# A decoder layer on eight cores: the gate projection ahead of a barrier, and two buffers for the GLA state

### What is the reference?

```python
h   = LayerNorm(concat(meta, x))
p   = h @ w_in      # columns: x_lru | g_lru | q | k | v | g_gla | a_lr
# RG-LRU part: conv, scan, times gelu(g_lru)
# GLA part, 4 heads, dk = 64, dv = 128:
log_a = log_sigmoid(a_lr @ al_w + al_b) / 16
S_new = exp(sum of log_a) * S + (k * decay)^T v     # recurrent over chunks
o     = within-chunk attention + (q * decay) S
y_gla = RMSNorm(o) * gn_g * silu(g_gla)
h = LayerNorm(alpha*h + concat(y_lru, y_gla) @ w_out)
h = LayerNorm(alpha*h + (silu(h @ wg) * (h @ wu)) @ wd)
```

### What was edited?

The five alpha-rank projections and the gate projection of the first head pair are recorded ahead of the barrier; the names `GG0`, `UB0` and `U0` of the LRU arrays are added to their writes, and the arrays in `big` are reordered so that they lie where those LRU arrays lay. Both head pairs' states are loaded right after the barrier, that of the second pair into `gb`, which held the scaled LayerNorm gains. The gains are loaded and scaled after both head pairs, ahead of the second barrier.

```diff
         S.dma("sp", osm_out, osm[:], reads=["osm"])
-        S.barrier()
-        O_BL, O_QK, O_KT, O_VT, O_SG, O_S0, O_X, O_KSV, O_SB = 0, 2096, 4192, 5280, 7456, 9552, 11600, 13696, 14464
+        O_BL, O_X, O_QK, O_SG, O_KT, O_VT, O_S0, O_KSV, O_SB = 0, 2104, 4208, 6312, 8416, 9504, 11680, 13728, 14496
...
-        S0 = big[:, O_S0:O_S0 + 2048].rearrange("p (j v) -> p j v", v=128)
+        S0s = [big[:, O_S0:O_S0 + 2048].rearrange("p (j v) -> p j v", v=128),
+               gb[:].rearrange("p a b -> p (a b)").rearrange("p (j v) -> p j v", v=128)]
+        S0keys = [["S0_0"], ["gb0", "gb1"]]
...
             proj_fm(WC, "wgu", 512, 16, hT, "hT", n, b)
...
-                 reads=["bank%d" % b], writes=["aT"])
-        for hp in range(2):
+                 reads=["bank%d" % b], writes=["aT", "GG0", "UB0"])
+
+        def gproj(hp, extra):
             for hl in range(2):
...
-                        reads=["bank%d" % b], writes=["sg"])
+                        reads=["bank%d" % b], writes=["sg"] + extra)
+
+        gproj(0, ["U0"])
+        S.barrier()
+        for hp in range(2):
+            for hl in range(2):
+                S.dma("sp", S0s[hp][64 * hl:64 * hl + 64, :, :],
+                      sg_in.rearrange("j h d v -> h d j v")[2 * hp + hl], writes=S0keys[hp])
+        for hp in range(2):
+            S0 = S0s[hp]
+            S0k = S0keys[hp]
+            if hp == 1:
+                gproj(1, [])
...
             if hp == 1:
                 S.dma("pool", ws[:], w_out.rearrange("(ko p) c -> p ko c", p=128), writes=["ws"])
-                load_gb(0, lng[0], ALPHA)
                 load_brow(0, lnb[0], ALPHA)
-                load_gb(1, lng[1], ALPHA)
                 load_brow(1, lnb[1], ALPHA)
-            for hl in range(2):
-                S.dma("sp", S0[64 * hl:64 * hl + 64, :, :],
-                      sg_in.rearrange("j h d v -> h d j v")[2 * hp + hl], writes=["S0"])
...
+        load_gb(0, lng[0], ALPHA)
+        load_gb(1, lng[1], ALPHA)
         S.barrier()
```

More of the change, by code:

```diff
@@ L724, in build_nc @@
                     out=S0v, in0=S0v, in1=ebs[:, 4 * n4:4 * n4 + 4].unsqueeze(2).to_broadcast([128, 4, 128]),
-                    op=ALU.mult), reads=["S0", "ebs"], writes=["S0"])
+                    op=ALU.mult), reads=S0k + ["ebs"], writes=S0k)
                 S.op("dve", lambda e, n4=n4, S0v=S0v: e.tensor_tensor(
                     out=S0v, in0=S0v, in1=ps[:, SB[n4], :].rearrange("p (j v) -> p j v", v=128), op=ALU.add),
-                    reads=["S0", "bank%d" % SB[n4]], writes=["S0"])
+                    reads=S0k + ["bank%d" % SB[n4]], writes=S0k)
             for hl in range(2):
                 S.dma("sp", gla_s.rearrange("j h d v -> h d j v")[2 * hp + hl], S0[64 * hl:64 * hl + 64, :, :],
-                      reads=["S0"])
+                      reads=S0k)
             S.op("dve", lambda e: e.memset(S32[:], 0.0), reads=["S32"], writes=["S32"])
@@ L868, in build_nc @@
                 for j in range(NS):
-                    S.op("pe", lambda e, hl=hl, j=j: e.matmul(
+                    S.op("pe", lambda e, hl=hl, j=j, S0=S0: e.matmul(
                         ps[:, OBof(16)[hl], 32 + j:33 + j], lhsT=S0[64 * hl:64 * hl + 64, j, :],
                         rhs=qs[64 * hl:64 * hl + 64, j:j + 1], start=True, stop=True),
-                        reads=["S0", "qs"], writes=["bank%d" % OBof(16)[hl]], signal=(j == NS - 1))
+                        reads=S0k + ["qs"], writes=["bank%d" % OBof(16)[hl]], signal=(j == NS - 1))
             rms_a(4)
```

### What does the profiler show before the change?

One profiled execution on the slowest core, in us unless ns is written; L12 is line 12 of the kernel. 1 busy time (PEld: TensorE's weight loads), 2 busy tenths in 40 slices (PEclk: granted clock), 3 DMA queues, 4 the chain that ended last, 5 costly groups with the idle time before them and its releaser, 6 DMA issues.

```text
span 1207.3 us, 14598 instructions; the slowest of 8 cores (1200.1 to 1207.3 us)
## 1 busy us (share of the span) xinstructions
PE 949.6 (79%) x4650; PEld 454.2 (38%) x4650; DVE 538.8 (45%) x994; ACT 427.0 (35%) x750; POOL 97.6 (8%) x108
## 2 busy tenths in 40 slices
PE   2439553098778983788996999999999999999870
PEld 2324221045335461234443444433444444444320
DVE  5747677403352122532998122255312243222787
ACT  4752666545142454331776211100111101112553
POOL 1110111100011000021000011100011100110000
PEclk9999885589655895556998899999999999999995
DMA  5490000050011104105324333310534404330222
GB/s 131 126 150 2 1 1 1 2 105 1 2 34 38 36 1 70 36 3 96 96 88 100 45 36 36 36 18 1 88 36 38 42 1 68 38 36 9 83 91 109
DMA packets 72595, 58.17 MB, mean 48 GB/s; under 512 B 50020, under 2 KB 59892, under 8 KB 72520
## 3 DMA queue, kind: packets, MB, share of 16 engines
q0 software_dynamic: 54208, 24.84, 17.1%
q1 hardware_dynamic: 18312, 32.39, 9.3%
HBM read 71.24 MB, written 10.82 MB: 68 GB/s over the span
## 4 chain that ended last, share of the span: by engine, by line
PE 58%; DVE 19%; ACT 10%; issue 8%; DMA 3%; POOL 1%; DVEq 1%; ACTq 0%; SPq 0%; POOLq 0%
PE ps L1002 26%; PE ps L1030 10%; PE ps L395 7%; PE ps L811 3%; PE ps L682 3%; PE ps L869 2%; PE ps L717 2%; DVE s_big L1043 2%; DVE s_ht L1091 2%; DMA s_xin<-xp 2%; PE ps L374 2%; DVE s_ht L1088 2%; DVE s_big L549 1%; ACT s_hT L384 1%; DVE s_hT L388 1%
## 5 line engine op out<-in xcount | busy, mean ns | idle before, releaser
L1002 PE MATMUL ps<-s_hT,s_wgu 128*128 128x512 bf16 (+1 forms) x1760 | 316.0, 342 | 0.4 <-ACT s_hT L384 0.4
L1002 PEld LDWEIGHTS ps<-s_hT,s_wgu 128*128 128x128 bf16 x1760 | 147.4, 98 | 169.6 <-issue 4.6
L1007 ACT ACTIVATE s_stmp<-ps 128x512 f32<-128x512 f32 (+1 forms) x110 | 57.2, 520 | 379.4 <-PE ps L1002 379.3
L1030 PE MATMUL ps<-s_ws,s_ymT 128*128 128x512 bf16 (+1 forms) x748 | 172.6, 385 | 14.0 <-DVE s_big L1043 13.4
L1010 DVE TENSOR_TENSOR s_ymT<-s_stmp,ps 128x512 bf16<-128x512 f32 (+1 forms) x110 | 65.0, 591 | 249.7 <-PE ps L1002 246.7
L395 PE MATMUL ps<-s_hT,s_ws 128*128 128x512 bf16 (+1 forms) x480 | 97.2, 367 | 23.0 <-DVE s_big L485 21.5
L1030 PEld LDWEIGHTS ps<-s_ws,s_ymT 128*128 128x128 bf16 (+1 forms) x748 | 70.6, 99 | 106.1 <-issue 30.8
L395 PEld LDWEIGHTS ps<-s_hT,s_ws 128*128 128x128 bf16 x480 | 42.9, 103 | 77.2 <-issue 38.3
L1038 DVE TENSOR_TENSOR s_big<-s_big,ps 128x1024 f32<-128x1024 f32 (+1 forms) x34 | 41.5, 1221 | 65.7 <-PE ps L1030 65.7
L914 PE MATMUL ps<-s_ws,s_ymT 128*128 128x512 bf16 (+1 forms) x272 | 66.9, 390 | 0.0
L384 ACT ACTIVATE s_hT<-ps,s_pvec 128x128 bf16<-128x128 f32 (+1 forms) x136 | 50.6, 453 | 29.2 <-PE ps L374 29.0
(11 more groups left out here) (164 smaller groups left out, 1129.9 us busy)
## 6 DMA issues: line engine op xcount, KB each, us to landing
s_ht<-xp SPq DMA_DIRECT2D x16, 512.0 KB, 3.8
y_p<-s_ht SPq DMA_DIRECT2D x15, 512.0 KB, 2.6
s_xin<-xp SPq DMA_DIRECT2D x14, 512.0 KB, 3.9
s_wgu<-wg POOLq DMA_DIRECT2D x22, 256.0 KB, 4.5
s_wgu<-wu POOLq DMA_DIRECT2D x22, 256.0 KB, 4.3
s_ws<-w_in POOLq DMA_DIRECT2D x2, 2048.0 KB, 19.5
s_ws<-wd POOLq DMA_DIRECT2D x2, 1792.0 KB, 13.7
s_big<-sg SPq DMA_DIRECT2D x4, 512.0 KB, 5.3
```

Source lines behind the costliest of these rows:

```text
L1002: S.op("pe", lambda e, k=k, g=g, b=b, n0=n0, N=N, slot=slot: e.matmul(ps[:, b, 0:N], lhsT=wgu_v[:, slot, g, k, :], rhs=hT[:, k, n0:n0 + N] ...
L1007: S.op("act", lambda e, bg=bg, N=N, sp_=sp_: e.activation(out=stmp[:, sp_, 0:N], in_=ps[:, bg, 0:N], func=AF.Silu), reads=["bank%d" % bg], ...
L1030: S.op("pe", lambda e, fl=fl, half=half, b=b: e.matmul(ps[0:P, b, :], lhsT=ymT[:, fl, c0:c0 + P], rhs=ws[:, fl, 512 * half:512 * half + 51 ...
```

### How fast was the old version?

| | |
|---|---|
| median of 2 runs | 1209.29 us (1207.99 to 1210.59) |
| the profiled execution | 1208.93 us, its slowest core's span 1207.3 us |
| spans of the 8 cores | 1200.1 to 1207.3 us |
| granted TensorE clock of the two dies, mean | 0.859 and 0.862 of full speed |
| TensorE matmul busy | 949.6 us, 79% of the span |
| VectorE, ScalarE, GpSimd busy | 538.8, 427.0, 97.6 us |
| share of TensorE in the chain that ended last | 58% (VectorE 19%, ScalarE 10%, DMA 3%) |

### Did it help?

New time over old: 0.9956, so close to no change.

| | before | changed |
|---|---|---|
| median | 1208.39 us (10 runs) | 1203.36 us (11 runs) |
| ratio to before, 95% interval | | 0.9956 [0.9946, 0.9966] |
| the profiled execution | 1208.93 us | 1203.98 us |
| span of its slowest core | 1207.3 us | 1202.4 us |
| median span of the cores of die 0, die 1 | 1203.8, 1202.5 us | 1197.2, 1194.9 us |

All ratios in this document are taken over fast runs: in some executions of either kernel the cores of one die show a lower granted clock and take longer, as in one of the 11 runs of the changed kernel (1239.43 us, clock 0.834 to 0.844 on that die).

What follows compares the result with a forecast made beforehand. The prediction saw a serial chain around the change, not a full engine, with the w_in transfer bounding q and k. Its terms, -15 - 2 + 3.3 = -13.7 us, gave 1195.5 us, range 1187 to 1203.

Steps and rivals of the forecast that it cites:

- the projections fit beside the LRU tail: Last LRU step: 120 projection matmuls run ahead of the barrier, eight banks letting TensorE run ahead; gate projection ends near 241 us.
- the alpha chain to start some 23 us earlier: After the first barrier: with the 120 projections (23.67 us) done ahead of it, the alpha chain starts some 23 us earlier.
- 15 us at the v projection: First head pair: w_in lands near 259, then q, k and transposes; v projection starts near 276.5 instead of 291.35 us.
- 2 us in the second head pair: Second head pair: two scalings of gb, 1.04 us each, leave a serial ScalarE stretch; 2 us saved.
- 3.3 us lost ahead of the second barrier: End of second head pair: gb loaded after state matmuls, then scaled; barrier opens near 559.5 instead of 556.19 us.
- the way to a slower kernel: After first barrier: state loads (10.6 us) precede w_in, q and k at half clock (15.8 more): 1222 us; slower by over 2%: 0.02.

### Why was the prediction wrong?

**The main cause.** The moved barrier stands below the line that records the transfer of the second half of w_in, and a barrier of this scheduler waits for every DMA recorded so far. In the changed kernel TensorE had finished the moved projections at 241.69 us and then stood idle for 18.21 us, the other engines with it (ScalarE, the last of them, had drained its bank at 242.54), until that transfer had landed; the alpha projection, which does not read w_in at all, started at 259.90 us. With the barrier left in place but not waiting for that one transfer, the alpha projection started at 241.50 us and the kernel took 1197.5 us, 0.9889 of the kernel before; with the transfer issued near 188 us, so that it had landed long before the barrier, 1186.5 us, 0.9801. The change as it is measured 0.9956, 1203.4 us. The forecast was 0.9886: with that one wait gone it would have been met, as far as the interval [0.9837, 0.9942] can tell.

**Right: the projections fit beside the LRU tail.** It said that they would end near 241 us; they ended at 241.69, and the last of their PSUM banks was drained at 242.54. TensorE ran them without a gap for 24.46 us, so ScalarE's drain, which the prediction watched, did not hold them up.

**Wrong: "the alpha chain to start some 23 us earlier".** The prediction expected this of the alpha projection and what follows it, and it is the step that failed. It started 4.75 us earlier (259.90 against 264.65). The prediction reckoned with the transfer only as a bound on the q and k projections, which read it, and took the barrier to open when the projections were done. It did not list what is recorded between the barrier's old and new place, and the transfer of w_in is the first thing there.

**Mis-sized in its place: 15 us at the v projection.** Measured 4.5 us (291.35 to 286.85). The prediction took the alpha chain to run while the transfer was under way, so that only the 80 projections of q and k and the transposes were left after the landing. With the alpha chain bound to start after the landing, 26.95 us lie between the alpha and the v projection, as in the kernel before (26.70), and the lead of 4.75 us is simply passed on. The two slowest cores also differ in where their LRU part ended (store of `osm` at 239.19 us before, at 241.02 with the change); counted from there the v projection came 6.3 us earlier. The reckoning that followed, landing near 259 us, then 15.8 us of projections and 2 us of transposes, was sound for a barrier that does not wait for the transfer: with the barrier freed from it, the v projection started at 278.63 us, where 276.5 was forecast.

**Right: 2 us in the second head pair.** Two scalings of the gains were to leave a serial stretch there. Between the last drain of the v projection and the expansion of the values (VectorE) lay 15.1 us (454.35 to 469.44), now 13.2 (449.08 to 462.29): 1.9 us, the two scalings.

**Right: 3.3 us lost ahead of the second barrier.** The gains, loaded and scaled late, were to cost this. Measured 3.2 us. From the last small matmuls to the first load behind the barrier 4.20 us became 7.42, because the gains can be loaded only once the state in their buffer has been read.

**Did not come: the way to a slower kernel.** The prediction feared that both pairs of state loads, 10.6 us, would go ahead of the transfer and that q and k would run at half clock. The loads were issued from 259.38 us, behind the transfer, and the 80 projections took 16.14 us, where they took 16.07 before. Its price was also too small for its own rows: 10.6 us is two loads of 5.3 us, and both pairs are four.

**The sum.** -4.5 - 1.9 + 3.2 gives -3.2 us; the slowest core's span fell by 4.9. Of the 1.7 us between, 0.8 are the v projection of the first head pair itself, which took 15.12 us in place of 15.89, at a granted clock of 1.00 (287 to 302 us) where it was 0.94 (291 to 307 us). With that the sum is at -4.0, and 4.1 us are seen where the second barrier opens; 0.8 us more were gained behind it and were not traced to a cause. The slowest core is another one than before, and the eight cores' gains were uneven: the v projection came earlier by 2.5 to 9.7 us, 6.9 in the mean. Two things spread the cores. The transfer is issued at 235.06 us on the earliest and at 241.28 on the latest (237.55 and 241.53 before), and the time from its issue to the start of the alpha projection differs by core, from 15.7 to 19.3 us. Their start there had a spread of 3.9 us before (260.71 to 264.59) and has one of 9.2 now (250.75 to 259.90). The median spans of the two dies fell by 6.6 and 7.6 us, but the metric is the slowest core's time.

**What the change's name says is not what made it faster.** Before the change no compute engine waited for the state loads: those of the second head pair were issued from 393.14 us and took 5.2 us each, and the expansion of the values, which comes ahead of the first use of the state, began at 469.44 us. The second buffer with the late gains, without the moved barrier, measured 1.0008 [0.9978, 1.0039] of the kernel before. The gain, as far as there is one, is by difference that of the projections moved over the LRU tail; they were not run alone.

### What carries over to other kernels?

When a barrier moves down past work, write down everything that is recorded between its old and its new place: all of it joins the barrier, and a long transfer there becomes a wait of every engine, even of those that never read it. Before moving work off a place, ask what that work was covering: here 23.67 us of projections covered a transfer of 18.6 us, and moving them paid in full only once the transfer was moved too. And a buffer lent to a second use is paid for where its first content must be brought back.

### What did the runs show of the hardware?

The idle TensorE came back at the lower clock: after its 18.21 us of idling the granted clock was 0.50 (1.2 GHz) in the stretch from 260 to 270 us, and the ten alpha matmuls took 7.45 us, where they took 3.85 in the kernel before, with a granted clock of 0.96 (close to 2.4 GHz) in that stretch. It cost little: from the start of the alpha projection to that of the v projection 26.95 us passed, against 26.70 before and 25.92 with the transfer issued early, where TensorE had idled for 2.67 us and the ten matmuls took 5.37. In the chain of waits ScalarE and VectorE hold 19.0 of these 26.95 us.

A state load slows down beside the transfer of w_in. The two loads of a pair write the same name, so the scheduler issues the second only when the first has landed, and the time from the first issue to the end of the second shows how long the first took. With nothing beside it that was 5.93 us; with the barrier freed from the transfer, where the first load was issued 2.0 us behind it, 19.42 us, of which SyncE waited 18.1 for the first load to land; with the two buffers alone, where the second pair fell into the transfer, 17.60 us. A pair issued 0.5 us ahead of the transfer took 6.99 us in the kernel before and 7.99 with the two buffers alone. No compute engine waited for a state load in those stretches.
